# One weight load in flight instead of five on the sample cores of a hybrid decoder step

## What was changed

The load of slabs 9 to 67 waits until the slab right before it has been used, so that one load is in flight; all other slabs wait as before for the slab five earlier. The ring keeps its five buffers.

```diff
 RING, SLOT = 5, 2560
+
+ALONE = range(4 + RING, 4 + 4 * KT)
...
         if i >= RING:
-            self.wait_used(sp, i - RING + 1)
+            self.wait_used(sp, i - (1 if i in ALONE else RING) + 1)
         src, parts = self.slabs[i]
```

## What the kernel has to compute

```python
h = rmsnorm(x, norm_g)                       # sample: 32 tokens x 2048
proj = h @ w_in                              # 2048 x 10304
...
def key_inv_rms(rows, w_uk):                 # rows of the paged cache
    kn = jnp.einsum('...kl,lhd->...khd', rf[..., :KV_LORA], w_uk)
    ss = jnp.sum(kn * kn, -1) + jnp.sum(rf[..., KV_LORA:] ** 2, -1)[..., None]
    return lax.rsqrt(ss / QK_DIM + EPS)
```

## Baseline

| | us |
|---|---|
| time, median of 3 (lowest to highest) | 1028.91 (1025.66 to 1032.26) |
| the profiled execution, its own time | 1023.49 |
| its span, core 2 (the slowest) | 1021.9 |
| prompt cores 0, 2, 4, 6, spans | 1017.7, 1021.9, 1017.6, 1016.4 |
| sample cores 1, 3, 5, 7, spans | 765.1, 773.9, 766.3, 773.1 |
| mean granted TensorE clock, core 2 and core 1 | 0.995 and 0.834 |

### Profiler output for the unedited kernel

The page is one execution under the profiler, slowest core; times in us unless marked ns, Lnnn a source line. Parts: engine busy times, 40 slices in busy tenths (PEclk is TensorE's granted clock), DMA queues, the critical chain, the costliest instruction groups (busy, mean ns, idle before and its releaser), DMA issues. The chain is left out here.

```text
span 1021.9 us, 17688 instructions; the slowest of 8 cores (765.1 to 1021.9 us)
## 1 busy us (share of the span) xinstructions
PE 975.1 (95%) x7238; PEld 851.1 (83%) x7238; DVE 564.2 (55%) x881; ACT 529.7 (52%) x930; POOL 582.7 (57%) x242
## 2 busy tenths in 40 slices
PE   5999999999999999999999999999987999898996
PEld 4999998998999899999998999999876567666442
DVE  6781486278618752864496358627886451545300
ACT  6555566455646555555555555755674333344310
POOL 0677775776677667766775877577743335411000
PEclk9999999999999999999999999999999999999999
DMA  8267554655465645555676456454674987545281
GB/s 292 85 190 211 183 186 137 217 176 187 143 210 175 152 171 176 171 162 158 181 165 171 150 168 182 139 202 152 182 211 153 418 327 266 191 190 204 111 328 65
DMA packets 36885, 192.52 MB, mean 188 GB/s; under 512 B 6256, under 2 KB 7472, under 8 KB 16064
## 3 DMA queue, kind: packets, MB, share of 16 engines
q1 hardware_dynamic: 36800, 191.34, 57.5%
HBM read 187.93 MB, written 3.39 MB: 187 GB/s over the span
## 5 line engine op out<-in xcount | busy, mean ns | idle before, releaser
L549 POOL TENSOR_TENSOR p_w_lo<-p_raw,p_w_hi 128x1024 fp32r<-128x1024 f32 x214 | 525.0, 2475 | 251.5 <-ACT p_w_hi L687 223.1
L103 PE MATMUL bank<-p_h_hi,p_w_hi 128*128 128x272 f32 x1280 | 376.1, 294 | 15.9 <-DVE p_w_lo L284 12.8
L105 PE MATMUL bank<-p_h_hi,p_w_lo 128*128 128x272 f32 x1280 | 371.1, 290 | 0.0
L104 PE MATMUL bank<-p_h_lo,p_w_hi 128*128 128x272 f32 x1280 | 368.9, 288 | 0.0
L687 ACT ACTIVATE p_w_hi<-p_raw 128x1024 fp32r<-128x1024 f32 x214 | 214.5, 1050 | 223.9 <-PE bank L105 188.7
L103 PEld LDWEIGHTS bank<-p_h_hi,p_w_hi 128*128 128x128 f32 x1280 | 241.5, 189 | 17.8 <-DVE p_w_lo L284 13.0
L104 PEld LDWEIGHTS bank<-p_h_lo,p_w_hi 128*128 128x128 f32 x1280 | 242.0, 189 | 0.3
L105 PEld LDWEIGHTS bank<-p_h_hi,p_w_lo 128*128 128x128 f32 x1280 | 241.3, 189 | 0.0
L856 DVE SCALAR_TENSOR_TENSOR p_cacc<-p_cbuf,p_conv_w,p_cacc 128x272 f32<-128x272 f32 x144 | 157.8, 1096 | 18.5 <-ACT p_cacc L696 15.1
L103 PE MATMUL bank<-p_y_hi,p_w_hi 128*128 128x272 f32 x448 | 131.7, 294 | 3.1 <-DVE p_x L849 3.1
L105 PE MATMUL bank<-p_y_hi,p_w_lo 128*128 128x272 f32 x448 | 129.1, 288 | 0.0
(11 more groups left out here) (250 smaller groups left out, 1215.8 us busy)
## 6 DMA issues: line engine op xcount, KB each, us to landing
p_raw<-in_a_units SPq DMA_DIRECT2D x111, 1024.0 KB, 5.7
t_slab<-in_b_w_in SPq DMA_DIRECT2D x20, 1024.0 KB, 9.1
t_slab<-in_b_w_out SPq DMA_DIRECT2D x16, 1024.0 KB, 7.6
p_cumb<-cum_rows SPq DMA_DIRECT2D x30, 272.0 KB, 6.3
t_slab<-in_q_units SPq DMA_DIRECT2D x6, 1024.0 KB, 15.4
p_raw<-in_kva_units SPq DMA_DIRECT2D x5, 1024.0 KB, 7.9
p_raw<-in_uk_units SPq DMA_DIRECT2D x4, 1024.0 KB, 15.0
t_w_uv<-in_w_uv SPq DMA_DIRECT2D x4, 1024.0 KB, 10.0
```

What stands on the lines that cost most here:

```text
L103: nc.tensor.matmul(out, a[0], b[0], start=start, stop=False)
L104: nc.tensor.matmul(out, a[0], b[1], start=False, stop=False)
L105: return nc.tensor.matmul(out, a[1], b[0], start=False, stop=stop)
L549: nc.gpsimd.tensor_tensor(w_lo[u % 2][:, c], raw[u % 2][:, c], w_hi[u % 2][:, c].bitcast(F32), ALU.subtract).then_inc(lo_done, 1)
```

## Forecast, written ahead of the run

The four prompt cores were taken to set the end, with sample cores finishing some 248 us earlier. Slower sample slabs stayed inside that slack and prompt effects were small either way, giving 1029 us, range 1019 to 1046, without an explicit sum.

## Measured

The edit saved 0.87% of the run time.

| | before | after |
|---|---|---|
| time, median of 8 (lowest to highest), us | 1030.4 (1023.58 to 1032.56) | 1020.46 (1018.82 to 1022.73) |
| the profiled execution, its own time | 1023.49 | 1019.04 |
| its span, slowest core | 1021.9 (core 2) | 1017.0 (core 0) |
| core 2, span, profiled execution | 1021.9 | 1014.5 |
| sample cores 1, 3, 5, 7, spans | 765.1, 773.9, 766.3, 773.1 | 947.2, 965.1, 937.2, 952.4 |

The ratio is 0.9913, with a 95% interval of 0.9885 to 0.9941: about 9 us faster. The forecast was no change. Ratios here leave out executions in which one half of the chip ran over 1% longer than the other, or which took over 1.5% longer than the fastest of the same kernel; medians, and the median spans and counts of single cores further down, are over all executions.

A forecast was written before the change was run, and what follows sets the result against it.

The forecast's parts named there:

- The cost inside the sample program: Sample cores, slabs 9 to 67: 2.3 to 3.4 us more each, 135 to 200 us together, ending near 910 to 975 us.
- The sum of 7.1 us per slab: Sample cores: load 5.8 us, matmuls 1.07 and semaphores some 0.2 in series; 6.2 to 7.4 us taken as the range.
- Freed bandwidth brings the prompt cores little: Prompt cores: TensorE busy 297.81 of 300 and 415.12 of 420 us, so at most about 7 us of idle could go.
- The later sample stages cost the prompt's tail a few microseconds: Sample stages move into the prompt's tail, where the prompt core reads 298 GB/s for 80 us; a few microseconds may be lost.
- the forecast's first: Whole kernel: the change counts only if it eats the sample cores' 248 us slack or reaches prompt cores through shared memory.

## Review

### Why the prediction was wrong

The main cause: the change delays the end of the sample cores from about 770 to about 950 us, and with that a disturbance of one prompt core's DMA no longer falls into the prompt program. That prompt core is core 2, which before the change mostly ended last; in the traces the disturbance begins some 66 to 81 us after core 3, a sample core, has ended. With the loads left as they were, and the sample cores only kept alive with additions until some 950 us, the kernel took 1021.99 us against 1028.86 for the kernel before run beside it (ratio 0.9945, 0.9918 to 0.9972), over half of what the change itself gains (0.9913, 0.9885 to 0.9941), with intervals that overlap. With the change in place but the sample's attention part left out, so that the sample cores ended at 746 to 765 us (medians), it took 1036.92 us, with a ratio of 0.9984 (0.993 to 1.0038); core 2 ended after 1023 us in 10 of 14 executions, and in none of 8 with the change as it is. The time after, 1020.46 us, lies near the lower edge of the forecast range of 1019 to 1046, and a gain of 0.9% within the 1% held likeliest. That is luck: no change was forecast, the gain is real, and what brought it is not in the forecast.

- **The cost inside the sample program: right.** The forecast was 2.3 to 3.4 us more per slab and an end at 910 to 975 us. Slabs 9 to 67 followed each other every 6.7 to 6.8 us on average instead of 4.0 to 4.1, and the sample cores ended at 937.2 to 965.1 us, before the prompt cores. The sum of 7.1 us per slab was a little high: alone in flight a load landed in 5.3 and 5.5 us (medians of cores 5 and 7) instead of the 5.8 put in, and its 0.2 us for semaphores stands in no row.
- **Freed bandwidth brings the prompt cores little: right, but it is not nothing.** With slabs 9 to 67 cut to an eighth of their bytes and everything else as before, the time stayed at 1029.25 us (ratio 0.9978, 0.9942 to 1.0014). One early wait near 75 us is 0.7 to 1.7 us longer in the trace of before than after the change, on all four prompt cores, and is as short with the cut slabs. Set matmul by matmul beside the trace of before, core 2 is 3.1 us ahead by 80 us with the change, and 2.0 to 2.7 us ahead in the three other traces in which slabs 9 to 27 were loaded one at a time or cut; in the three in which they were loaded as before it lies between 0.1 us ahead and 0.5 us behind. That fits the 3 us which the late end alone leaves over (core 2's median span is 1018.5 us there and 1015.3 after the change), but it is one trace each, core 0 does not show it, and the part was not timed by itself.
- **The later sample stages cost the prompt's tail a few microseconds: wrong.** Core 2's loads of uk units there landed in 6.5 us with the sample cores running, and in 15.0 us with them gone (6.2 us with them alive but loading nothing).
- **The step that failed** is the forecast's first, an "only if": the change counts only if it eats the slack (the 248 us by which the sample cores ended earlier) or reaches the prompt cores through the memory that both read. A later end inside the slack was put at nothing. But the early end of the sample cores was itself followed by slow loads on the prompt core's path, and with that end moved by additions, and the loads as before, the kernel took 1021.99 us instead of 1028.86.
- **What could have been seen.** In the page of before, loads of 1 MB landed in 5.7 us (in_a_units) but in 15.0 us (in_uk_units) in the tail, with every sample core already silent. The chain of waits gave 2% of the span to that one load, and it was passed over. The profiled execution was also a lucky one: 1023.49 us, the lowest of the eight being 1023.58 and their median 1030.4, so it showed 3 of the 10 us that a typical execution loses against the kernel after.

A load of 1 MB counts as landed only when the slowest of sixteen engines has delivered its share. In the trace with one load in flight for slabs 28 to 67 alone, core 2's last share of one load came 16.5 us after the fifteenth, while the engine's packets took 0.6 to 0.8 us instead of 0.31. The Trainium skill, "DMA: Bandwidth & Descriptors", section "Why a DMA increments its semaphore by 16 and not by 1", says that a DMA's engines finish independently and only the full 16 means that all data landed; this trace agrees, with its last share 16.5 us behind. Its page "Perfetto Trace Analysis", section "What 'DMA-bound' means", names specific DMA engines first among what a DMA-bound kernel can be bound on; here the sixteen together were mostly at 13 to 25 GB/s while the packets came one after another, as from one engine.

What stays open: what uses that engine. The trace of core 2 shows no packets that explain it. Nor is it settled whether core 3's end or that of any sample core is the trigger, whether it is the end of the program or only of its work, why core 2 suffers most (its median span before was 1027.2 us, the other prompt cores' 1018 to 1019), or whether the disturbance belongs to the chip, to what follows a program's end, or to the recording of the profile. None of this was tried. It is not one chip alone: before the change core 2 was the longest in 27 of 35 executions on one chip and in 18 of 23 on another.

### What to carry to other kernels

When cores run different programs, a core that ends early is not only slack: look at the slowest core's loads in the stretch after the others have ended. A load several times as long as others of its size, with the DMA busy share near zero and a trickle of 7 to 29 GB/s, was here one lagging engine, not a lack of bandwidth. Before crediting a reordering with a gain, run it with its side effect alone (here: the old order and a late end); and compare the profiled execution's time with the median before reading it as typical.

### What the runs showed of the hardware that was not expected

- Some 66 to 81 us after core 3 had ended (each counted from its own first instruction), the last share of core 2's loads began to lag, in six traces out of six in which core 3 ended before 900 us, and in neither of the two in which it ended at 959.9 and 965.1 us; there core 2 itself ended 49 to 58 us later. Where it was looked at packet by packet, the late engine took 0.6 to 0.8 us for 8192 bytes instead of 0.31. In the trace of the kernel before run once more, late shares of over 4 us were still landing 170 us after the first.
- Core 0 showed the same more mildly in five of these six: its worst share came 5.1 to 9.7 us late. Core 4 did in two of them, with up to 7.0 us, and core 6 in one, with 5.0 us.
- A neighbour that is alive but moves nothing (0.01 MB in 190 us) leaves the prompt core's loads as fast as one that is reading (uk units 6.2 and 6.5 us).
